# In the down projection's chunks, the second four weight tiles moved by 128 bytes and the second set of moving tiles placed 8448 bytes from the first; two retention tables reloaded per layer

**Trace summary.** One profiled execution on the slowest core, in us unless ns is written; L12 is line 12 of the kernel. 1 busy time (PEld: TensorE's weight loads), 2 busy tenths in 40 slices (PEclk: granted clock), 3 DMA queues, 4 the chain that ended last, 5 costly groups with the idle time before them and its releaser, 6 DMA issues.

```text
span 2275.2 us, 43600 instructions
## 1 busy us (share of the span) xinstructions
PE 2254.5 (99%) x18680; PEld 2247.6 (99%) x18680; DVE 1602.3 (70%) x2387; ACT 1031.1 (45%) x1183; POOL 0.2 (0%) x4
## 2 busy tenths in 40 slices
PE   9999999999999999999999999999999999999998
PEld 9999999999999999999999999999999999999997
DVE  8989866766665666666779898566666665666666
ACT  6446754443444343443544466444343444343444
POOL 0000000000000000000000000000000000000000
PEclk9999999999999999999999999999999999999999
DMA  8657564555555555555565665555555555555553
GB/s 299 210 202 252 168 207 167 195 184 182 191 180 173 193 182 191 181 172 187 194 206 202 218 233 190 188 181 173 193 183 180 194 179 174 191 182 189 182 174 115
DMA packets 121681, 434.48 MB, mean 191 GB/s; under 512 B 15760, under 2 KB 16144, under 8 KB 121488
## 3 DMA queue, kind: packets, MB, share of 16 engines
q1 hardware_dynamic: 112704, 407.94, 52.8%
q10 hardware_dynamic: 8784, 23.75, 3.1%
HBM read 422.09 MB, written 9.54 MB: 190 GB/s over the span
## 4 chain that ended last, share of the span: by engine, by line
PE 94%; DVE 4%; DVEq 1%; issue 0%; DMA 0%; ACT 0%; ACTq 0%
PE bank L621 31%; PE bank L620 31%; PE bank L619 31%; DVE wl L822 1%; DVEq L992 1%; DVE av L998 0%; DVE bank L1046 0%; DVE v L1048 0%; PE bank L749 0%; DVE xl L864 0%; DVE x L1289 0%; DVE k L1044 0%; DMA gains<-in_gains 0%; PE bank L716 0%; PE bank L704 0%
## 5 line engine op out<-in xcount | busy, mean ns | idle before, releaser
L273 ACT ACTIVATE wh<-raw 128x1024 fp32r<-128x1024 f32 x768 | 813.0, 1061 | 1178.1 <-PE bank L621 1171.3
L619 PE MATMUL bank<-xh,wh 128*128 128x264 f32 x4224 | 1195.5, 283 | 1.2 <-DVE wl L822 1.2
L621 PE MATMUL bank<-xh,wl 128*128 128x264 f32 x4224 | 1191.3, 282 | 0.0
L620 PE MATMUL bank<-xl,wh 128*128 128x264 f32 x4224 | 1189.2, 282 | 0.0
L822 DVE TENSOR_TENSOR wl<-raw,wh 128x1024 fp32r<-128x1024 f32 x768 | 915.5, 1219 | 13.1 <-ACT wh L273 6.9
L619 PEld LDWEIGHTS bank<-xh,wh 128*128 128x128 f32 x4224 | 792.5, 188 | 3.0 <-DVE wl L822 1.0
L620 PEld LDWEIGHTS bank<-xl,wh 128*128 128x128 f32 x4224 | 794.6, 188 | 0.4
L621 PEld LDWEIGHTS bank<-xh,wl 128*128 128x128 f32 x4224 | 793.5, 188 | 0.0
L621 PE MATMUL bank<-mh,wl 128*128 128x264 f32 x1920 | 544.4, 284 | 0.0
L619 PE MATMUL bank<-mh,wh 128*128 128x264 f32 x1920 | 542.3, 282 | 0.0
L620 PE MATMUL bank<-ml,wh 128*128 128x264 f32 x1920 | 541.6, 282 | 0.0
(11 more groups left out here) (209 smaller groups left out, 647.4 us busy)
## 6 DMA issues: line engine op xcount, KB each, us to landing
raw<-in_weights SPq DMA_DIRECT2D x768, 512.0 KB, 4.2
mh<-sample_rows ACTq DMA_DIRECT2D x8, 512.0 KB, 6.0
ml<-sample_rows ACTq DMA_DIRECT2D x8, 512.0 KB, 8.5
s_own<-in_ret_state ACTq DMA_DIRECT2D x4, 512.0 KB, 4.9
k<-in_ret_state ACTq DMA_DIRECT2D x4, 512.0 KB, 6.8
out_new_ret_sample<-s_own ACTq DMA_DIRECT2D x4, 512.0 KB, 4.4
out_new_ret_sample<-k ACTq DMA_DIRECT2D x4, 512.0 KB, 4.3
x<-in_x_in SPq DMA_DIRECT2D x3, 528.0 KB, 7.6
```

What stands on the lines that cost most here:

```text
L273: act.activation(blocks(wh, i), chunk_in(i), ACT.Copy).then_inc(hi_made, 1)
L619: pe.matmul(out, w_hi, rh, start=first, stop=False)
L620: pe.matmul(out, w_hi, rl, start=False, stop=False)
L621: return pe.matmul(out, w_lo, rh, start=False, stop=last)
```

**Timings so far.**

| what | value |
| --- | --- |
| time, median of 3 runs (range) | 2277.61 us (2277.47 to 2277.68) |
| span of the profiled execution | 2275.2 us |
| PE (TensorE matmuls) busy | 2254.5 us, 99% |
| PEld (weight loads, beside PE) busy | 2247.6 us, 99% |
| DVE (VectorE) busy | 1602.3 us, 70% |
| ACT (ScalarE) busy | 1031.1 us, 45% |
| granted TensorE clock | 9 (90% or more of full speed) in each of 40 slices |
| HBM | 190 GB/s over the span |

**Computes.**

```python
h = rmsnorm(x, g_mix)
z = h @ w_in                                   # 2048 -> 11 * 512
a_v, a_g, b_b, b_c, b_x, c_g, c_x, d_q, d_k, d_v, d_g = jnp.split(z, N_PROJ, axis=-1)
...                                            # conformer conv, short conv, RG-LRU, retention
mix = jnp.concatenate([y_a, y_b, y_c, y_d], axis=-1)
x = x + mix @ w_out
h2 = rmsnorm(x, g_ffn)
gpre, new_conv_ffn = causal_dwconv(h2 @ w_ffn_gate, conv_ffn, w_conv_ffn)
x = x + (jax.nn.silu(gpre) * (h2 @ w_ffn_up)) @ w_ffn_down    # 2048 -> 5632 -> 2048
```

**Patch.**

- A weight slot becomes two halves of 2304 bytes (four tiles and 128 bytes), so that a slot takes 4608 bytes in each of `wh` and `wl`, where it took 4352. In down chunks the second four tiles start at the second half, 128 bytes further than before; in all other chunks the eight tiles stand 544 bytes apart as before.
- The second set of hidden tiles is moved from tiles 4 to 7 of `mh`/`ml` to tiles 8 to 11: 8448 bytes from the first set.
- To make room, the decay mask and the inner decay are no longer held in SBUF. They are copied once from the input to a DRAM buffer, and loaded in every layer into the first tiles of `mh`, which are free at that point, before the retention uses them. The table load at the start is shorter by those two tables.

```diff
+HALF_SLOT = 4 * BLOCK + 32
...
-        wh, wl = sb("wh", [P, RING, 8, BLOCK], F32R), sb("wl", [P, RING, 8, BLOCK], F32R)
+        wh, wl = sb("wh", [P, RING, 2 * HALF_SLOT], F32R), sb("wl", [P, RING, 2 * HALF_SLOT], F32R)
...
-        N_TAB = 2 * T + 2 * HEADS * CH + HEADS + 2 * P + 1
+        N_TAB = 2 * T + HEADS + 2 * P + 1
...
+        def is_down(c):
+
+            c = c % CHUNKS - G_LOOP * 8
+            return c >= 0 and (c % 24 >= 16 or c >= (G_LAST - G_LOOP) * 8)
+
+        def blocks(t, c):
+
+            i = c % RING
+            if is_down(c):
+                return t[:, i, :].rearrange("p (g n) -> p g n", g=2)[:, :, 0:4 * BLOCK]\
+                    .rearrange("p g (b c) -> p g b c", b=4)[:, :, :, 0:P]
+            return t[:, i, 0:8 * BLOCK].rearrange("p (b c) -> p b c", b=8)[:, :, 0:P]
+
+        def block_of(t, c, b):
+
+            at = b * BLOCK + (32 if is_down(c) and b >= 4 else 0)
+            return t[:, c % RING, at:at + P]
...
+        tables = flat(mh)[:, 0:2 * HEADS * CH].bitcast(F32)
+        tables_dram = nc.dram_tensor("retention_tables", (P, 2 * HEADS * CH), F32, kind="Internal").ap()
...
         def hidden(half):
 
-            return mh[:, 4 * half:4 * half + 4, :], ml[:, 4 * half:4 * half + 4, :]
+            return mh[:, 8 * half:8 * half + 4, :], ml[:, 8 * half:8 * half + 4, :]
...
-            sync.dma_start(tab[:, :], tab_in).then_inc(tab_loaded, 16)
+            sync.dma_start(tab[:, :], tab_in[:, 0:N_TAB]).then_inc(tab_loaded, 16)
...
+                def h_copy_tables():
+                    act.dma_start(tables_dram, tab_in[:, N_TAB:N_TAB + 2 * HEADS * CH]).then_inc(tables_copied, 16)
+
+                def h_load_tables():
+                    act.wait_ge(tables_copied, 16)
+                    act.dma_start(tables, tables_dram).then_inc(tables_loaded, 16)
...
-                w_hi, w_lo = wh[:, i, b, 0:P], wl[:, i, b, 0:P]
+                w_hi, w_lo = block_of(wh, c, b), block_of(wl, c, b)
...
                 def masked():
                     on("scored", l)
+                    dve.wait_ge(tables_loaded, l * 16 + 16)
```

More of the change, by code:

```diff
@@ L139, in hybrid_step @@
         sin_t = tab[:, o:o + T]; o += T
-        mask_t = tab[:, o:o + HEADS * CH].rearrange("p (h i) -> p h i", h=HEADS); o += HEADS * CH
-        inner_t = tab[:, o:o + HEADS * CH].rearrange("p (h i) -> p h i", h=HEADS); o += HEADS * CH
         decay_t = tab[:, o:o + HEADS]; o += HEADS
@@ L156, in hybrid_step, with chunk_in @@
         s1_v = flat(dg)[:, 0:HEADS * CH].rearrange("p (h d) -> p h d", h=HEADS)
[L158 to L164, removed]
+        def is_down(c):
[10 more added lines that the diff above has]
+            return t[:, c % RING, at:at + P]
+        def chunk_in(c):
+            if is_down(c):
+                return raw[:, c % RING, :].rearrange("p (g b c) -> p g b c", g=2, b=4)
+            return raw[:, c % RING, :].rearrange("p (b c) -> p b c", b=8)
+        tables = flat(mh)[:, 0:2 * HEADS * CH].bitcast(F32)
+        mask_t, inner_t = (tables[:, n * HEADS * CH:(n + 1) * HEADS * CH].rearrange("p (h i) -> p h i", h=HEADS)
+                           for n in range(2))
+        tables_dram = nc.dram_tensor("retention_tables", (P, 2 * HEADS * CH), F32, kind="Internal").ap()
         rows_v = flat(dg)[0:B, 0:2 * HEADS * P].rearrange("p (c h d) -> p c h d", c=2, h=HEADS)
@@ L199, in hybrid_step @@
         gains_loaded, tab_loaded = sem("gains_loaded"), sem("tab_loaded")
+        tables_copied, tables_loaded = sem("tables_copied"), sem("tables_loaded")
         x_loaded = [sem(f"x_loaded{i}") for i in range(len(X_PARTS) - 1)]
@@ L272, in hi @@
                 act.wait_ge(chunk_used.sem, c + 1)
-                act.activation(blocks(wh, i), chunk_in(i), ACT.Copy).then_inc(hi_made, 1)
+                act.activation(blocks(wh, c), chunk_in(c), ACT.Copy).then_inc(hi_made, 1)
             def split_x(kk, gain):
@@ L527, in _ @@
                 plan += [(2 * m + 1, h_ag(m)) for m in range(4)]
-                plan += [(8, lambda: load_s(0)), (9, h_store_a), (11, swap(q, 11, "q_swap", "u_ready")), (12, h_load_wg),
+                plan += [(8, lambda: load_s(0)), (9, h_store_a), (11, swap(q, 11, "q_swap", "u_ready")), (12, h_load_wg), (14, h_load_tables),
                          (15, swap(k, 15, "k_swap", "q_rope")), (20, h_vt), (21, h_rows), (22, load_spread(0)), (22, load_spread(1)),
@@ L539, in _ @@
                 plan += [(61, lambda: std_of(l, 1)), (64, lambda: silu_gate(l, 0))]
+                if l == 0:
+                    plan += [(9, h_copy_tables)]
                 plan.sort(key=lambda item: item[0])
@@ L614, in on, with three @@
                 pe.wait_ge(S[name].sem, S[name].at(l, kk))
-            def three(out, i, b, rh, rl, first, last):
-                w_hi, w_lo = wh[:, i, b, 0:P], wl[:, i, b, 0:P]
+            def three(out, c, b, rh, rl, first, last):
+                w_hi, w_lo = block_of(wh, c, b), block_of(wl, c, b)
                 pe.matmul(out, w_hi, rh, start=first, stop=False)
@@ L630, in stream_chunk @@
                         before(kk)
-                    n = three(bank[:, m, 0:T], i % RING, b, rh[:, kk, :], rl[:, kk, :], kk == 0, kk == 15)
+                    n = three(bank[:, m, 0:T], chunk, b, rh[:, kk, :], rl[:, kk, :], kk == 0, kk == 15)
                     if b == 7:
@@ L666, in down @@
                             before(kk)
-                        n = three(bank[:, 4 + 2 * (j % 2) + b // 4, 0:T], (i + j) % RING, b, hh[:, kk, :], hl[:, kk, :],
+                        n = three(bank[:, 4 + 2 * (j % 2) + b // 4, 0:T], chunk + j, b, hh[:, kk, :], hl[:, kk, :],
                                   kk == 0, kk == 3)
@@ L817, in _, with lo @@
             tt, stt = dve.tensor_tensor, dve.scalar_tensor_tensor
-            def lo(i, made):
-                dve.wait_ge(hi_made, made)
-                tt(blocks(wl, i), chunk_in(i), blocks(wh, i).bitcast(F32), ALU.subtract).then_inc(lo_made, 1)
+            def lo(c):
+                dve.wait_ge(hi_made, c + 1)
+                tt(blocks(wl, c), chunk_in(c), blocks(wh, c).bitcast(F32), ALU.subtract).then_inc(lo_made, 1)
             n_lo = 0
@@ L830, in lows_to @@
                     n_lo += 1
-                    lo((n_lo - 1) % RING, n_lo)
+                    lo(n_lo - 1)
             def on(name, l, kk=1):
@@ L1307, in _tables @@
     decay = np.exp(log_g[None, :] * (CH - 1.0 - i)[:, None])
-    parts = [cos, sin, mask.reshape(P, -1), inner.reshape(P, -1), decay, np.eye(P), np.ones((P, P)), np.full((P, 1), EPS)]
+    parts = [cos, sin, decay, np.eye(P), np.ones((P, P)), np.full((P, 1), EPS), mask.reshape(P, -1), inner.reshape(P, -1)]
     return np.ascontiguousarray(np.concatenate(parts, axis=1).astype(np.float32))
```

**Effect.** Change in run time: -0.14%.

| | before | after |
| --- | --- | --- |
| time, median of 20 runs each (range) | 2277.55 us (2277.16 to 2278.32) | 2274.36 us (2273.84 to 2275.82) |
| ratio, 95% interval | | 0.9986 (0.998 to 0.9992) |
| span of the profiled execution | 2275.2 us | 2272.3 us |

What follows compares the result with a forecast made beforehand. TensorE was taken to bound the kernel, never waiting where the change acts; about 4 us from down stages, less possible bank waits, gave 3 us and 2274.6 us, 8 in 10 between 2271.8 and 2278.6.

Steps and rivals of the forecast that it cites:

- The cause: Down stages: weight-to-moving-tile distance, 128 bytes different modulo 256 from gate and up chunks, makes matmul starts 0.9 ns further apart.
- The sum: Down stages: reaching the gate and up rate saves 0.9 ns on 4,224 matmuls, about 4 us, taken as 3 us.
- a part that would stay: Down stages: waits for another bank every twelve matmuls may remain, so 3 us was taken instead of about 4 us.
- one slow half in each chunk: Down chunk, second hidden set: first twelve matmuls 1.46 us, last twelve 1.43, hinting that one half is slower.
- The way to a slower time: Odd slots shift 256 bytes; if pitch follows modulo 512, some 300 gate, up and input chunks cost 6 us, 2284 us.
- The tables: Table reloads cost little: 512 KB lands in about 4.2 us, issued several chunks before use, off TensorE's path.

**Why the prediction was right, and where it was not.**

**The cause.** The kernel became faster by 3.2 us (2277.55 to 2274.36) because TensorE starts the matmuls of the down chunks closer together: their 176 chunks (a chunk is eight weight tiles and 24 matmuls) took 509.5 us before and 506.8 us after, 2.77 us less before rounding, and the whole stretch of the weight-chunk matmuls became shorter by 2.81 us. The other 0.4 us is not located; the median of the kernel before moved by as much between the two sets of runs (2277.55 and 2277.09 us). In the down stages nothing waits less and no instruction was saved; TensorE was busy there throughout and at the full granted clock both times. What sets the pitch, the time from the start of one matmul to the start of the next, is the distance in SBUF between the weight tile and the moving tile, modulo 256 bytes. With all eight tiles of a down chunk 128 bytes off the distance of the gate and up chunks, twelve matmuls took 1460 ns; with that distance in the whole chunk, 1440. No shift other than by multiples of 128 bytes was run.

**Both moves are needed.** With everything changed but the 128 bytes between the two halves of a down slot, the kernel took 2276.92 us; with everything changed but the second hidden set (the four moving tiles that every other down stage reads), put back to 4224 bytes from the first, 2277.38 us. In the same comparison the kernel before took 2277.09. The far set alone leaves four of the eight tiles off in every down chunk; the 128 bytes alone put the chunks of the first set right and those of the second wholly wrong. Only both together give 1440 ns in every half of every down chunk, by the medians.

**The sum** was a down rate 0.9 ns a matmul above the gate and up rate, 4,224 matmuls, about 4 us, less a part that would stay: 3 us. Measured were 3.2 us, and 2.8 us in the down chunks. The 0.9 ns were read in one stage of the second hidden set and taken for all 22; the traces bear that out, with 2895 ns a chunk in the first set and 2897 in the second before the change, by the means. A part did stay: the down chunks take 2880 ns against 2873 for gate and up, 7 ns x 176 = 1.2 us. The prediction put it down to waits for another bank every twelve matmuls. No row stood behind that size, so that it came out near is luck, and the trace of the changed kernel speaks against the reason. Ten of the twelve distances in a half add up to 1194 ns in the down and in the gate and up chunks alike; the rest lies in the two around the change from one half to the next, 122.7 and 124.0 ns against 120.9 and 122.2. But gate and up chunks change bank too, every 48 matmuls, and there the same two distances are 120.9 and 122.2 ns as well. A change of bank alone costs nothing there, and what costs 3 to 4 ns in the down chunks stays open.

**The step that was too simple** is the picture of one slow half in each chunk, drawn from one chunk with 1.46 and 1.43 us. In the trace before that holds for every second chunk only. In the others both halves took 1452 ns or so, the one whose distance was right too. So a misplaced group of four can also slow an aligned one, and the cost can't be added up tile by tile. The group in front matters: in the kernel before, the first half of the first gate or up chunk behind a down stage is aligned, and it took 1452 or 1453 ns behind all ten stages that ended on a misplaced group, 1436 or 1437 behind all eight that ended on an aligned one. It is not the whole of it: within a down stage of the first set an aligned half behind a misplaced one took 1452 ns in the even weight slots and 1436 in the odd ones, and in a stage of the second set it was the other way round. In the first set this was so with slots 4352 bytes apart and with 4608, so the address of the slot is not the likely reason; but the even slots also go with one pair of banks and the odd ones with the other, and no run separates these. With the 128 bytes put into every chunk the spread was wider still: gate/up halves of 1449 to 1494 ns, and 24 us more in the weight-chunk matmuls than in the changed kernel.

**The way to a slower time** was a pitch that follows the distance modulo 512 bytes, by which moving the weight slots from 4352 to 4608 bytes apart would slow some 300 gate, up and input chunks, to 2284 us. It did not happen: gate and up chunks take 2873 ns in even and odd slots, before and after. Nor does the second hidden set, 8448 bytes from the first and so 256 beyond a multiple of 512, differ from the first: both 1440 ns. A shift by 256 bytes costs nothing here and one by 128 does.

**The tables** were forecast to cost little, and with only the tables reloaded, and slots and hidden sets as before, the kernel took 2276.98 us against 2277.09 for the kernel before, in the same comparison: no difference. In the changed kernel each load is issued 42 us ahead of VectorE's wait for it.

The Trainium skill, on the page "SBUF — State Buffer", section "Who interferes with whom", gives TensorE two independent read ports, one for the moving operand and one for the weight load, and names the port pair of VectorE and GpSimd as the only source of contention. By that the distance between the two tiles would not matter; here moving it by 128 bytes for all tiles of a down chunk cost 20 ns in every twelve matmuls, and the measurement decides. Why the distance matters is not shown by these runs.

**What to carry to other kernels.**

When TensorE never waits, compare the distance between matmul starts from stage to stage, in sums over hundreds of matmuls: 0.9 ns of 120 was the whole difference here, 0.7 of it the gain, and one chunk's two halves at a hundredth of a microsecond only hinted at it. Where a fast stage keeps one distance between weight and moving tiles modulo 256 bytes, give the slow one the same distance in all its combinations before timing it, since a half-done alignment can show nothing or be worse. A small table that stands in the way of such a layout can be reloaded when it is needed, if the load is issued long before its wait, as here 42 us before.

**What the runs showed of the hardware that was not expected.**

The pitch depends on where the two operands stand relative to each other, though the instructions, shapes and clock are the same: twelve matmuls of 264 columns take 1437 to 1440 ns where all tiles stand at the right distance, 1460 with all tiles of a down chunk 128 bytes off, and up to 1494 in a gate/up chunk with half of its tiles off. An aligned group can pay as well when it comes behind a misplaced one: 16 ns in twelve matmuls, behind ten of ten such stages of the kernel before. The pattern is almost without noise: in the kernel before the down chunks of one weight slot and one hidden set, 10 to 22 of them, mostly agree within 1 or 2 ns, so that differences of a few ns a chunk can be read from a single trace.
